# The first output projection divided by rows, its first half spread over the delta mixer's preparation and the head norms

### What is the reference?

```python
def ab_mixer(u, w_in, conv_w, a_log, dt_bias, a_out_g, bq_g, bk_g, sink, w_out):
    bsz, n, _ = u.shape
    proj = u @ w_in
    qa, ka, va, za, ba, aa, qb, kb, vb = split_cols(proj, AB_SIZES)
    ya = delta_mixer(qa, ka, va, za, ba, aa, conv_w, a_log, dt_bias, a_out_g)
    ...
    yb = window_mixer(qb, kb, vb, sink)
    return jnp.concatenate([ya, yb.astype(ya.dtype)], axis=-1) @ w_out
...
# in delta_mixer, at its end: the head norm and the gate
    o = rmsnorm(o, o_gain) * jax.nn.silu(hz.reshape(bsz, n, A_HEADS, A_DV).astype(jnp.float32))
...
# in the layer
    h = h + mix.astype(h.dtype)
    u = rmsnorm(h, mlp_norm_g[layer])
    h = h + jnp.square(jax.nn.relu(u @ w_ff1[layer])) @ w_ff2[layer]
```

### What was edited?

The two blocks of the projection's matrix are taken by rows: first rows 512 to 1023 (what the window attention's result is multiplied by), then rows 0 to 511. Each block gives eight parts of 12 matmuls (4 chunks x 3), and each part is added to `hidden` on VectorE. Four parts of the first block are issued in the delta mixer's preparation, four between the head norms, and the second block after them. To free a bank (b6) for the parts, the small products of the first chains share b7, the keys of two chains have other banks, and the order of the chains in the preparation is another: r0 and r1 first. The splits of the second block's quarters go behind the inversion, between the new values, and behind the head norms.

```diff
--- before.py
+++ after.py
@@ -143,7 +143,8 @@
     add("ab_qb", [[cols(x, 2064)]])
     add("ab_kvb", [[cols(x, 2576, 256), cols(x, 2048, 128, into=256)]])
     add("ab_qkvz", [[cols(x, c)] for c in range(0, 2048, BLOCK)])
-    add("ab_out", [[cols(w["w_out_ab"][0], c)] for c in (0, BLOCK)])
+    x = w["w_out_ab"][0]
+    add("ab_out", [[(None, 0, x[rows:rows + BLOCK].rearrange("(k p) n -> p k n", p=P))] for rows in (BLOCK, 0)])
 
     def relu_mlp(layer):
 
...
@@ -461,8 +462,14 @@
         delta_sq, delta_r = area(work, 0, 4, T), area(work, 4 * T, 4, T)
 
 
-        PREPARED = FIRST + CHAINS
-        CHAIN_BANKS = dict(zip(CHAINS, ((tile_bank[0], tile_bank[1]), (tile_bank[2], tile_bank[3]), (b4, b5), (b6, b7))))
+        PREPARED = CHAINS[0:2] + FIRST + CHAINS[2:]
+        CHAIN_BANKS = dict(zip(CHAINS, ((tile_bank[0], tile_bank[1]), (tile_bank[2], tile_bank[3]), (b4, b6), (b5, b7))))
+        KEY_BANKS = {2: tile_bank[1], 1: tile_bank[3]}
+        EARLY_PARTS = 4
+
+        def part_bank(t):
+
+            return b6 if t < EARLY_PARTS else tile_bank[t % 4]
         KEY_DECAYS, QUERY_DECAYS = ((0, 0), (2, 1), (1, 0), (1, 1)), ((0, 1), (1, 0), (1, 1), (2, 0))
         KEY_NORMS = ((1, 0), (1, 1), (2, 0), (0, 1))
         VALUES = ((0, 0), (2, 1), (1, 0), (1, 1), (2, 0), (0, 1))
...
@@ -476,6 +483,10 @@
 
             return CHAINS.index(chain) + 1
 
+        def products_order(chain):
+
+            return FIRST.index(chain) + 1 if chain in FIRST else CHAINS.index(chain) + 3
+
         def chain_at(level, chain):
 
             return 4 * (level - 1) + CHAINS.index(chain) + 1
...
@@ -489,13 +500,14 @@
 
         def first_bank(d, what):
 
-            return (b6, b7)[d][:, 64 * what:64 * what + 64]
+            at_ = 64 * (3 * d + what % 3)
+            return b7[:, at_:at_ + 64]
 
         def row_bank(chain):
             return first_bank(chain[1], 0) if chain[0] == 0 else CHAIN_BANKS[chain][0][:]
 
         def key_bank(chain):
-            return first_bank(chain[1], 1) if chain[0] == 0 else CHAIN_BANKS[chain][1][:]
+            return first_bank(chain[1], 1) if chain[0] == 0 else KEY_BANKS[chain[0]][:]
 
         def query_bank(chain):
             return first_bank(chain[1], 2) if chain[0] == 0 else CHAIN_BANKS[chain][0][:]
...
@@ -922,6 +934,10 @@
                     g = decay[0:n, c, 4 * d + h:4 * d + h + 1].to_broadcast([n, P])
                     mm = pe.matmul(row_bank(chain)[:, hs], g, table(("tri_f", "tri_b")[d])[0:n, 0:n], start=True, stop=True)
                 mm.then_inc(M["d_rows"], 1)
+
+            def delta_keys(chain):
+
+                s, e, n = tokens_of(chain)
                 for h, hs in enumerate(heads_of(n)):
                     mm = pe.matmul(key_bank(chain)[0:n, hs], qkv[:, 4 + h, s:e], qkv[:, 4 + h, s:e], start=True, stop=True)
                 mm.then_inc(M["d_gk"], 1)
...
@@ -950,15 +966,15 @@
 
             def first_turn():
                 for d in range(2):
-                    pe.wait_ge(M["f_x"], d + 1)
+                    pe.wait_ge(M["f_x"], 2)
                     for hs in heads_of(NMETA):
                         mm = pe.transpose(first_bank(d, 3)[0:NMETA, hs], inverse((0, d))[0:NMETA, hs], ident[0:NMETA, 0:NMETA])
                     mm.then_inc(M["f_t"], 1)
 
...
@@ -1000,6 +1016,12 @@
 
                 w_bank, x_bank = CHAIN_BANKS[chain]
                 x, w = inverse(chain), wt[chain]
+                if level == 1:
+                    pe.wait_ge(M["d_nn"], len(PREPARED))
+                    if chain == CHAINS[2]:
+                        pe.wait_ge(tile_read, tile_at[first_of("ab_out")] + EARLY_PARTS)
+                    if chain == CHAINS[3]:
+                        pe.wait_ge(M["f_x"], 8)
                 pe.wait_ge(M["d_w_copied"], chain_at(level, chain))
                 if level < TOP:
                     pe.wait_ge(M["d_x"], chain_at(level, chain))
@@ -1079,28 +1101,49 @@
                 for h, hs in enumerate(heads_of(tokens_of(chain)[2])):
                     pe.matmul(O_BANKS[chain[0]][:, hs], old(h), decayed_queries(*chain)[:, hs], start=False, stop=False)
 
+            def window_part(t):
+
+                b = first_of("ab_out")
+                if t % 2 == 0:
+                    split_ready(b, t // 2)
+                if t <= EARLY_PARTS:
+                    pe.wait_ge(tile_read, tile_at[b] + t)
+                bank = part_bank(t)
+                cols = slice(t % 2 * P, (t % 2 + 1) * P)
+                hi, lo = quarter(w_hi, b, t // 2), quarter(w_lo, b, t // 2)
+                for k in range(4):
+                    pe.matmul(bank[:, 0:T], hi[:, k, cols], a_hi[:, 4 + k], start=k == 0, stop=False)
+                    pe.matmul(bank[:, 0:T], hi[:, k, cols], a_lo[:, 4 + k], start=False, stop=False)
+                    mm = pe.matmul(bank[:, 0:T], lo[:, k, cols], a_hi[:, 4 + k], start=False, stop=k == 3)
+                mm.then_inc(tile_summed, 1)
+
             def gated_delta():
                 pe.wait_ge(M["d_copied"], 6)
+                r0, r1, r2, r3 = CHAINS
+                delta_rows(r0)
+                delta_rows(r1)
+                delta_keys(r0)
+                delta_keys(r1)
                 pe.wait_ge(operand_split, window_ready)
-                r0, r1, r2, r3 = CHAINS
                 for chain in FIRST:
                     delta_first(chain)
-                delta_rows(r0)
-                delta_rows(r1)
+                window_part(0)
+                delta_rows(r2)
+                delta_queries(r0)
                 first_turn()
-                delta_queries(r0)
+                window_part(1)
+                delta_rows(r3)
+                delta_queries(r1)
                 first_w(1)
-                delta_rows(r2)
+                window_part(2)
                 first_x(1)
-                delta_queries(r1)
+                delta_queries(r2)
                 first_w(2)
+                window_part(3)
                 first_x(2)
-                delta_queries(r2)
+                delta_queries(r3)
                 first_w(3)
                 first_x(3)
-                pe.wait_ge(M["f_x"], 8)
-                delta_rows(r3)
-                delta_queries(r3)
                 for level in range(1, TOP + 1):
                     for chain in CHAINS:
                         chain_w(level, chain)
@@ -1354,8 +1397,9 @@
             window_ready = op[0]
 
             gated_delta()
-            head_norms([(1, T, ones)] * 4)
-            out_product("ab_out", full, chunks_ready(4) + [window_ready] * 4)
+            head_norms([(1, T, ones)] * 4, between=lambda i: window_part(EARLY_PARTS + i))
+            op[0] += 4
+            block_wide(first_of("ab_out") + 1, 0, 4, full, op[0] - 4)
             mlp_relu("mlp0", full)
 
 
...
@@ -1990,19 +2034,20 @@
                                          ACT.Copy, scale=-1.0)
                 ins.then_inc(M["d_blocks"], 1)
 
+            r0, r1, r2, r3 = CHAINS
+            decays(r0)
+            decays(r1)
+            gather_blocks(r0)
+            gather_blocks(r1)
             for chain in FIRST:
                 decays(chain)
-            decays(CHAINS[0])
-            gather_blocks(CHAINS[0])
-            decays(CHAINS[1])
-            gather_blocks(CHAINS[1])
+            decays(r2)
+            decays(r3)
             first_copy(1)
-            decays(CHAINS[2])
+            gather_blocks(r2)
             first_copy(2)
-            gather_blocks(CHAINS[2])
+            gather_blocks(r3)
             first_copy(3)
-            decays(CHAINS[3])
-            gather_blocks(CHAINS[3])
             for level in range(1, TOP + 1):
                 for chain in CHAINS:
                     bank = CHAIN_BANKS[chain][0]
@@ -2019,6 +2064,9 @@
                                                  CHAIN_BANKS[chain][0][rows, 0:HALF].rearrange("p (h i) -> p h i", h=4)
                                                  [:, :, at_:at_ + 32], ACT.Copy)
                         ins.then_inc(M["d_x5"], 1)
+            out_block = phases["ab_out"].first
+            for q in range(2):
+                split_high(out_block + 1, q)
             for i, chain in enumerate(KEY_NORMS):
                 n = 4 * tokens_of(chain)[2]
                 act.wait_ge(M["d_wk"], i + 1)
@@ -2056,7 +2104,9 @@
 
             gated, gts = [0], slice(0, T)
             gated_norms([(o_delta[:, h], T, 1.0 / P, T, (M["d_o_read"], 3)) for h in range(4)], range(4))
-            residual("ab_out", "mlp0", slice(0, T))
+            for q in range(2, 4):
+                split_high(out_block + 1, q)
+            closing_down(out_block + 1, "mlp0", slice(0, T))
             norm_rs(rs, T)
             mlp_relu("mlp0", "attn1", slice(0, T))
 
...
@@ -2412,6 +2462,8 @@
                         if i + 1 < n:
                             gate_source(i + 1)
                         gates(i)
+                        if fill is not None:
+                            fill(i)
                         if between is not None:
```

(72 more changed lines are left out.)

### What does the profiler show before the change?

How to read it: one execution, slowest core, us unless ns; L and a number is a source line. 1 busy time by engine, 2 the same in 40 slices (tenths; PEclk the granted TensorE clock), 3 DMA queues, 4 the chain that set the end, 5 groups by cost and what they waited for, 6 DMA issues and landing times.

```text
span 1606.7 us, 32152 instructions
## 1 busy us (share of the span) xinstructions
PE 1549.6 (96%) x12948; PEld 1491.2 (93%) x12948; DVE 1112.0 (69%) x2018; ACT 790.4 (49%) x1368; POOL 179.7 (11%) x200
## 2 busy tenths in 40 slices
PE   7987899999999999999999999999999999999997
PEld 6875898999999799999998899999999999999997
DVE  5884555776777767777868665776767666666666
ACT  4537225443454654444744565544455546554443
POOL 2690201000021020000100102000020001100000
PEclk9999698999999999999999999999999999999999
DMA  6321002444545045454534433656455355255551
GB/s 216 140 71 53 1 3 91 172 157 179 186 160 191 28 158 203 164 209 162 188 124 157 158 107 122 203 175 201 167 170 183 121 190 177 77 186 184 184 196 67
DMA packets 125816, 236.33 MB, mean 147 GB/s; under 512 B 2615, under 2 KB 50026, under 8 KB 125690
## 3 DMA queue, kind: packets, MB, share of 16 engines
q1 hardware_dynamic: 124201, 230.24, 41.1%
q0 software_dynamic: 1296, 4.26, 0.9%
q10 hardware_dynamic: 192, 0.05, 0.0%
HBM read 233.49 MB, written 1.05 MB: 146 GB/s over the span
## 4 chain that ended last, share of the span: by engine, by line
PE 85%; DVE 8%; issue 2%; ACT 2%; DMA 1%; POOL 1%; ACTq 0%; DVEq 0%; POOLq 0%
PE ps L632 49%; PE ps L679 6%; PE ps L678 6%; PE ps L677 6%; PE ps L640 5%; PE ps L822 2%; DVE w_lo L2298 2%; PE ps L783 1%; PE ps L728 1%; DVE hidden L2349 1%; PE ps L763 1%; DVE mx L2654 1%; PE ps L796 1%; ACT w_hi L1626 1%; POOL square_sum L3283 1%
## 5 line engine op out<-in xcount | busy, mean ns | idle before, releaser
L1626 ACT ACTIVATE w_hi<-raw 128x1024 fp32r<-128x1024 f32 x440 | 461.0, 1051 | 277.0 <-PE ps L679 135.7
L2298 DVE TENSOR_TENSOR w_lo<-raw,w_hi 128x1024 fp32r<-128x1024 f32 x440 | 544.8, 1238 | 9.4 <-ACT w_hi L1626 9.4
L632 PE MATMUL ps<-u_hi,w_hi 128*128 128x256 f32 (+1 forms) x1480 | 427.6, 289 | 3.0 <-issue 1.2
L632 PE MATMUL ps<-u_hi,w_lo 128*128 128x256 f32 (+1 forms) x1480 | 421.4, 285 | 0.0
L632 PE MATMUL ps<-u_lo,w_hi 128*128 128x256 f32 (+1 forms) x1480 | 420.9, 284 | 0.0
L632 PEld LDWEIGHTS ps<-u_hi,w_hi 128*128 128x128 f32 x1480 | 281.1, 190 | 8.1 <-issue 4.5
L632 PEld LDWEIGHTS ps<-u_hi,w_lo 128*128 128x128 f32 x1480 | 281.2, 190 | 0.0
L632 PEld LDWEIGHTS ps<-u_lo,w_hi 128*128 128x128 f32 x1480 | 280.2, 189 | 0.6
L632 PE MATMUL ps<-a_hi,w_hi 128*128 128x256 f32 (+1 forms) x864 | 247.4, 286 | 1.0 <-DVE a_lo L2313 0.4
L632 PE MATMUL ps<-a_lo,w_hi 128*128 128x256 f32 (+1 forms) x864 | 244.6, 283 | 0.0
L632 PE MATMUL ps<-a_hi,w_lo 128*128 128x256 f32 (+1 forms) x864 | 244.5, 283 | 0.0
(11 more groups left out here) (426 smaller groups left out, 2242.4 us busy)
## 6 DMA issues: line engine op xcount, KB each, us to landing
raw<-in_w_ff_dram SPq DMA_DIRECT2D x32, 2048.0 KB, 7.7
raw<-in_ffn_w_gu_dram SPq DMA_DIRECT2D x44, 1024.0 KB, 7.0
raw<-in_ffn_w_down_dram SPq DMA_DIRECT2D x10, 2048.0 KB, 7.7
raw<-in_xa_w_kv_dram SPq DMA_DIRECT2D x8, 2048.0 KB, 7.9
raw<-in_od_w_in_dram SPq DMA_DIRECT2D x6, 2048.0 KB, 7.7
raw<-in_w_in_ab_dram SPq DMA_DIRECT2D x5, 2048.0 KB, 7.7
raw<-in_ev_w_in_dram SPq DMA_DIRECT2D x5, 2048.0 KB, 7.7
raw<-in_xa_w_q_dram SPq DMA_DIRECT2D x4, 2048.0 KB, 7.9
```

Of the source, the lines that this page charges most:

```text
L632: mm = pe.matmul(bank[:, 0:n], wx[:, q, k * P:(k + 1) * P], x[ux][:, k, ts], start=k == 0 and i == 0, stop=k == KD - 1 and i == 2)
L1626: act.activation(quarter(w_hi, b, q), raw_quarter(b, q), ACT.Copy).then_inc(high_split, 1)
L2298: dve.tensor_tensor(quarter(w_lo, b, q), raw_quarter(b, q), quarter(w_hi, b, q).bitcast(F32), ALU.subtract)\
```

### How long did it take before?

| | before |
|---|---|
| device time, median of 3 | 1615.46 us (1614.97 to 1618.35) |
| the profiled execution | 1608.75 us, span 1606.7 us |
| PE busy | 1549.6 us (96%) |
| VectorE busy | 1112.0 us (69%) |
| ScalarE busy | 790.4 us (49%) |
| chain that ended last | PE 85%, DVE 8%, issue 2%, ACT 2% |

### What was predicted before the run?

The prediction took the stretch behind the mixer as bound by TensorE's own queue. It summed 12.9 gained there, 1 in the preparation, less 2.5 for VectorE's crowding: about 11.5 us faster, 1604 us, range 1598 to 1611.

### Did it help?

The kernel now needs 1.1% less time.

The changed kernel takes 1595.6 us (median of 4 executions, 1593.27 to 1598.19) where the kernel before takes 1615.22 us in the same comparison. The ratio is 0.9892, 95% interval 0.9876 to 0.9909: 17.4 us faster (14.7 to 20.0). The prediction said 1604 us, 11.5 us faster, with a range of 1598 to 1611.

The account below looks back on a forecast made before the run.

Parts of the forecast that it names:

- The stretch behind the mixer: Behind the mixer's last copy: 26.1 us of projection, less 11.7 remaining, less 1.5 for the norms, gains 12.9 us.
- The norms' chain: Between the head norms: 5.9 us of added matmuls in a 7.5 us gap lengthen the norms by about 1.5 us.
- the gap in front of the projection: From the mixer's last copy at 249.15 us to 256.66 us TensorE has little to do: 7.5 us.
- cold start: At the projection's start: first 23 matmuls take 0.236 us each, against 0.122 at full clock; 2.7 us more in all.
- The clock behind the mixer: Behind the mixer's last copy: with matmuls between the head norms TensorE stays busy, so the granted clock holds.
- The crowded tail: Behind the mixer: the next block's splits and additions crowd from 26 into 12 us on VectorE, costing 2.5 us.
- The preparation: In the mixer's preparation: 5.9 us of work, less about 3 of gaps, less some 4 of clock: cost about -1 us.
- The parts as keepers of the clock: In the mixer's preparation, at granted clock 0.50 in part: a higher clock with the added matmuls saves some 4 us.

### Why was the prediction right in direction and too small?

The main cause of the measured 17.4 us: of the projection's 192 matmuls 96, 11.7 us of TensorE's time, left the stretch behind the norms, where TensorE was the bound (37.8 of 40.1 us busy), for places where it waited: four parts of 12 matmuls went into the mixer's preparation (the early parts), four between the head norms (the late parts). From the mixer's last copy to the next norm's scale factor the time fell from 40.06 to 28.08 us. With all eight put behind the norms, and the next block's splits with them, only 2.7 us of the gain are left, and they are not clear of zero (6.1 us faster to 0.6 slower). A second, smaller cause lies in the mixer: preparation, inversion and states fell together from 90.2 to 84.0 us. The step of the forecast that failed is the one on the mixer's preparation: it priced gaps and clock, and left out the order of the chains, which the change alters too.

- **The stretch behind the mixer** (forecast: 12.9 us gained, less 2.5 us for the crowded work of VectorE, so 10.4 us; measured 12.0 us). Right in mechanism, and the runs divide it. With all eight parts of the window half behind the norms the stretch takes 38.4 us, 1.6 less than before. With four of them in the mixer's preparation it takes 32.9 us, 5.6 less, about their 5.9 us of work. With the other four between the norms it takes 28.1 us, 4.8 less again. Taken the other way round, four between the norms first, the two steps are 2.5 and 7.9 us (38.4, 36.0, 28.1), as the clock fell in that profile too, so only their sum is firm. The norms' chain grew by 2.0 us where 1.5 were forecast: the last low part of their results is there 10.0 us behind the mixer's last copy, where it was 8.0 us. The forecast took the gap in front of the projection as 7.5 us, up to 256.66 us in the trace before; six of its products had already run there from 254.15 us on. Its cold start of 2.7 us is 2.6 us by its own rows, and its terms add up to 11.4 us and not 11.5. None of this decides the outcome.
- **The clock behind the mixer** (forecast: it holds). Right in the profiled execution. The granted clock is 1.00 (2.4 GHz) from the mixer's last copy on, where it was 0.50 (1.2 GHz) for some 10 us; with the four late parts behind the norms instead of between them it was 0.50 for some 10 us again. Parts between the norms do not secure it by themselves: of three kernels that had them there and none in the preparation, two showed a clock of 0.50 right behind the last copy, and the third 1.00.
- **The crowded tail** (forecast: 2.5 us lost, as VectorE's splits and additions crowd from 26 into 12 us). Wrong in size: they went from 25 to 15 us, and the trace shows nothing lost. VectorE is busy without a gap from 258 to 266 us, and so is TensorE, whose longest wait for a result of VectorE there is 0.2 us. By the forecast's own terms 0.4 us is left for it at most (26.1 us of projection before, less 11.7, less the 2.0 us of the norms, is 12.4; measured 12.0). I had priced the sum of VectorE's work, when what counts is whether each split is there before TensorE reaches it.
- **The preparation** (forecast: 5.9 us of work, less 3 us of gaps, less 4 us of clock, so 1 us gained). This is the step that failed: preparation, inversion and states together gained 6.2 us. I had read gaps and clock and taken the order of the chains as neutral. Both halves of that were off. In the old order, 48 matmuls added to the preparation cost 3.3 us there and gave 0.2 us back behind it, so gaps and clock were worth 2.9 us and not 7. And in this stage the order was worth more than either. With the new order and no part at all in the preparation, the preparation alone already falls from 35.6 to 29.4 us. With the last chain put back behind the levels of the first chains it takes 34.9 us. So 5.5 us of that fall come with the place of one chain, whose steps went one after the other. The chain of waits of the kernel before shows them (start, us, what):

```profile
188.01 2.09 PE ps L923 x8
...
190.13 1.14 DVE work L2750 x4
...
191.29 0.63 ACT work L1970
191.92 0.49 ACT mx L1977
...
192.55 2.05 PE ps L935 x8
194.60 1.47 PE ps L991 x23
```

In these 6.6 us one chain's rows, differences, exponentials and query products go from engine to engine, the two TensorE pieces at half clock, and beside them TensorE has only this chain's own products of keys (1.91 us). In the code this chain waits for the first chains because its bank for rows and queries (b6) is one that they use; the diff gives it another (b5).

- **The parts as keepers of the clock** (forecast: 4 us saved in the preparation). In part true, and in another stage. Without parts the preparation takes 29.4 us, with them 30.4 us, though it has 5.9 us more work; the inversion with the states takes 57.6 and 53.5 us, and 2.3 of those 4.0 us are its first 128 matmuls (6.05 and 3.79 us), which run partly at half clock without the parts. Together 3.0 us gained by having this work there; a second profile of the same code up to the norms gives 1.5 us (30.4 and 55.1 us). But 48 matmuls added to the preparation of the kernel before made it 5.2 us slower (3.1 to 7.3): in its order the clock fell again in the last chain's series.
- **The matmuls that are gone.** The change makes the products of keys with keys once for a block of tokens and not once for each direction, 16 matmuls less, which I had not seen. With the last chain back in its old place they are worth nothing that the stages show: 34.6 us with them made again, 34.9 us without. With the new order no run tests them.

The sum from the traces is 18.2 us: 12.0 behind the mixer; 3.2 from the new order (6.2 less in the preparation, 3.0 more in the inversion and the states: 1.2 in the first 128 matmuls, which run more at half clock, 1.8 later); 3.0 from the early parts. The last two figures rest on single profiles that differ by a microsecond or two among themselves. The totals of many executions give the same picture: moving the four late parts back behind the norms costs 5.3 us, taking the four early parts out of the preparation 9.5 us, both together 14.7 us, so the two act nearly independently and leave 2.7 us for order, banks and division, where the stages show 4.9. That these 2.7 us are a gain at all is not shown.

Not settled: in the two runs with the new order and no part in the preparation the clock also fell at about 213 us, amid work that is the same in all these kernels; it did not do so in the kernel before, nor with the last chain put back. It may account for most of the other 1.8 us of the inversion. No run isolates what brings it.

### What carries over to other kernels?

Before the gaps and the clock of a stage are priced, follow the chain of waits through the end of the stage: one chain's steps over three engines with nothing beside them can be worth more than the gaps (here 5.5 us of 35.6), and what holds them there may be only a shared bank. A division by rows makes half of a projection independent of what comes last, and that half costs little where TensorE waits; the higher clock may show its gain one stage later. And what a changed order gains in one stage can be given back in the next, so compare the sum, and the totals of many executions. A helper engine that is fully busy costs nothing as long as each of its results is there before it is wanted.

### What did the hardware show that I had not expected?

The clock at a given place is not the same from one profile to the next. The changed kernel and the one with only the late parts moved are the same up to the norms. Yet the first 64 matmuls of the inversion took 2.08 us in one profile and 3.39 us in the other, and the inversion with the states 53.5 and 55.1 us. The Trainium skill, TensorE: Matmul & The Clock Gate, section "What's actually happening", says that one and the same kernel shows another number of slow matmuls at its start from run to run. These two profiles show a difference of that kind in the middle of a kernel. A microsecond or two between single profiles of such kernels decides nothing.

VectorE's low split of a quarter of a block and GpSimd's addition are longer when they overlap, and it is the one that starts second that grows. In the kernel before the split mostly started first; it took 1.22 us, and the addition beside it 1.22 us:

```profile
265.30 1.22 DVE L2298 TENSOR_TENSOR w_lo<-raw,w_hi 128x1024 fp32r<-128x1024 f32 x1
265.93 1.22 POOL L3283 TENSOR_TENSOR square_sum<-square_sum,squares 128x272 f32<-128x272 f32 x1 [2.92 <-ACT squares L1648]
```

The last of them started the other way round, and there the addition took 0.78 and the split 1.81 us:

```profile
284.10 0.78 POOL L3283 TENSOR_TENSOR square_sum<-square_sum,squares 128x272 f32<-128x272 f32 x1 [1.81 <-ACT squares L1648]
284.15 1.81 DVE L2298 TENSOR_TENSOR w_lo<-raw,w_hi 128x1024 fp32r<-128x1024 f32 x1
```

In the changed kernel three of the splits there are of the second kind (the first row below is two additions, one after the other; the first of them starts before the split):

```profile
261.12 2.73 POOL L3351 TENSOR_TENSOR square_sum<-square_sum,squares 128x272 f32<-128x272 f32 x2 [0.68 <-ACT squares L1692]
261.43 1.79 DVE L2348 TENSOR_TENSOR w_lo<-raw,w_hi 128x1024 fp32r<-128x1024 f32 x1
```

The Trainium skill, SBUF — State Buffer, section "SBUF: two separate sides", says that a VectorE instruction with two inputs from SBUF and a GpSimd instruction that reads SBUF lock a pair of ports against each other: the one that starts first has it for its whole length, and the other is blocked. The rows fit that: in the first pair the addition is 0.44 us longer than in the second, in the second the split is 0.59 us longer than in the first. No run here tested that the lock is what stretches them.
